# Two column chunks of a residual update handed to GpSimd at two stage changes of a fused two-block kernel

## The edit

GpSimd updates chunks 2 and 3 of the first half at both seams: it scales the products by the inverse root in place, then adds them to h, ahead of its low parts. VectorE updates chunks 0 and 1 of each half in `added`; chunks 2 and 3 of the second half move into its turn, behind the rests k = 1 and k = 3. A gain product goes ahead of `total(q, 1)`. ScalarE's first rounding is split: 512 columns ahead of the last Square, 1536 behind the root. Its second moves from k = 4 to k = 8 of the turn at the first seam. Fillers are 1 and 6 in place of 14 and 3, and 8 in place of 18; the second seam transposes one half after the other. Also in the diff: one semaphore is shared where there were two, and later counts are renumbered.

```diff
-            def lo(n, s, added):
-
-                pool.wait_ge(add_done, added)
+            def lo(n, s):
+
                 pool.wait_ge(hi_ready, n + s + 1)
                 pool.tensor_tensor(wlo[:, s, :], raw[:, s, :], whi[:, s, :], ALU.subtract).then_inc(lo_pool, 1)
 
-            lo(C, 0, 8)
-            lo(C, 1, 8)
+            def add_rest(q):
+
+                pool.wait_ge(inverse_ready, q + 1)
+                pool.wait_ge(post_done, 8 * q + NC)
+                for c in (2, 3):
+                    at = tmp[:, 0, c * BANK:(c + 1) * BANK]
+                    own.mark(pool.tensor_scalar(at, at, st[:, RS:RS + 1], None, ALU.mult))
+                for c in (2, 3):
+                    hc = h[:, 0, c * BANK:(c + 1) * BANK]
+                    own.wait(pool, 3 - c)
+                    pool.tensor_tensor(hc, hc, tmp[:, 0, c * BANK:(c + 1) * BANK], ALU.add).then_inc(rest_added, 1)
+
+            add_rest(0)
+            lo(C, 0)
+            lo(C, 1)
             pool.wait_ge(post_done, 8)
             pool.dma_start(gB[:, :], norm_ffn_post.to_broadcast([P, D])).then_inc(gain_in, 16)
-            lo(ZV, 0, 16)
-            lo(ZV, 1, 16)
+            add_rest(1)
+            lo(ZV, 0)
+            lo(ZV, 1)
...
                 for b in range(TOK * NC):
+                    if b == TOK * NC - 1:
+                        a.wait_ge(mm_done, n - 1)
+                        a.wait_ge(raw_in[0], n * 4 + 16)
+                        fn(whi[:, 0, 0:BANK], raw[:, 0, 0:BANK], ACT.Copy)
                     if b < TOK * NC - 1:
                         a.wait_ge(tok_done, 7 * q + b + 1)
                     else:
...
                         a.wait_ge(var_ready, 3 + 2 * q + u + 1)
                         bias = st[:, BIAS2 + u:BIAS2 + u + 1] if q else st[:, EPS_AT:EPS_AT + 1]
                         root(st[:, SS + u:SS + u + 1], st[:, RT + u:RT + u + 1], 1.0 / D, bias)
-                hi(n, 0)
+                fn(whi[:, 0, BANK:D], raw[:, 0, BANK:D], ACT.Copy).then_inc(hi_ready, 1)
...
             def row_squares(q, t):
 
-                a.wait_ge(add_done, 8 * q + NC * (t + 1))
+                if t == 0:
+                    a.wait_ge(add_done, 6 * q + 2)
+                    a.wait_ge(rest_added, 2 * q + 2)
+                else:
+                    a.wait_ge(add_done, 6 * q + 6)
...
-            turn(1, V_FPRE, 0, C, {4: 1})
+            turn(1, V_FPRE, 0, C, {8: 1})
...
+            def row_update(t, c):
+
+                hc = h[:, t, c * BANK:(c + 1) * BANK]
+                V.scalar_tensor_tensor(out=hc, in0=tmp[:, t, c * BANK:(c + 1) * BANK], scalar=st[:, RS + t:RS + t + 1],
+                                       in1=hc, op0=ALU.mult, op1=ALU.add).then_inc(add_done, 1)
+
             def post(q, gain):
...
                 def added(t):
                     v.wait_ge(root_ready, 2 + 4 * q + t + 1)
-                    own.mark(V.reciprocal(st[:, RS + t:RS + t + 1], st[:, RT + t:RT + t + 1]))
-                    own.wait(v)
+                    if t == 0:
+                        V.reciprocal(st[:, RS:RS + 1], st[:, RT:RT + 1]).then_inc(inverse_ready, 1)
+                        v.wait_ge(inverse_ready, q + 1)
+                    else:
+                        own.mark(V.reciprocal(st[:, RS + t:RS + t + 1], st[:, RT + t:RT + t + 1]))
+                        own.wait(v)
                     v.wait_ge(post_done, 8 * q + NC * (t + 1))
-                    for c in range(NC):
-                        hc = h[:, t, c * BANK:(c + 1) * BANK]
-                        V.scalar_tensor_tensor(out=hc, in0=tmp[:, t, c * BANK:(c + 1) * BANK], scalar=st[:, RS + t:RS + t + 1],
-                                               in1=hc, op0=ALU.mult, op1=ALU.add).then_inc(add_done, 1)
+                    row_update(t, 0)
+                    row_update(t, 1)
 
                 v.wait_ge(gain_in, gain)
                 for b in range(NC):
@@ -1631,8 +1659,8 @@
                 gained(NC)
                 gained(NC + 1)
                 added(0)
+                gained(NC + 2)
                 total(q, 1)
-                gained(NC + 2)
                 gained(NC + 3)
                 added(1)
...
+                    if k in (1, 3):
+                        row_update(1, 2 + k // 2)
...
             def turn_rows_of(q, i, bank, halves=range(TOK)):
 
                 for t in halves:
-                    pe.wait_ge(add_done, 8 * q + NC * t + (NC if t == 0 else i // 2 + 1))
+                    if t == 0 and i >= 4:
+                        pe.wait_ge(rest_added, 2 * q + i // 2 - 1)
+                    else:
+                        pe.wait_ge(add_done, 6 * q + 2 * t + i // 2 + 1)
...
-            keep_clock(1, 14)
+            keep_clock(1, 1)
             for i in range(3):
                 turn_rows_of(0, i, 0, (0,))
-            keep_clock(1, 3)
+            keep_clock(1, 6)
             turn_rows_of(0, 3, 0, (0,))
...
-            keep_clock(2, 18)
-            pe.wait_ge(add_done, 8 + NC + 1)
+            keep_clock(2, 8)
+            pe.wait_ge(post_done, 16)
             for i in range(4):
-                turn_rows_of(1, i, 4)
+                turn_rows_of(1, i, 4, (0,))
+            for i in range(4):
+                turn_rows_of(1, i, 4, (1,))
```

More of the change, by code:

```diff
@@ L275, in build_program @@
         ws_in = sem("ws_in")
-        bs_in = sem("bs_in")
         wr_in = sem("wr_in")
@@ L329, in build_program @@
         post_done = sem("post_done")
+        inverse_ready = sem("inverse_ready")
+        rest_added = sem("rest_added")
         feat_half = sem("feat_half")
@@ L413, in build_program @@
         z_scale = sem("z_scale")
-        act_own = sem("act_own")
         dve_own = sem("dve_own")
@@ L617, in _ @@
             pool.dma_start(bsB[:, :, :].rearrange("p h i -> p (h i)"),
-                           sgu_b_s_2.rearrange("l h i -> l (h i)").to_broadcast([P, HEADS * SBLK])).then_inc(bs_in, 16)
+                           sgu_b_s_2.rearrange("l h i -> l (h i)").to_broadcast([P, HEADS * SBLK])).then_inc(bias_in, 16)
             pool.dma_start(brow[:, 0:GROUPS], b_router_group_2.to_broadcast([P, GROUPS])).then_inc(bias_in, 16)
@@ L707, in _ @@
                 for q in range(NC):
-                    pool.wait_ge(add_done, 16 + t * NC + q + 1)
+                    pool.wait_ge(add_done, 12 + t * NC + q + 1)
                     pool.tensor_tensor(tmp[:, t, q * BANK:(q + 1) * BANK], h[:, t, q * BANK:(q + 1) * BANK],
@@ L744, in _ @@
         def _(a):
-            own = Tally(act_own)
             fn = nc.scalar.activation
@@ L1176, in row_square @@
             def row_square(t, c):
-                a.wait_ge(add_done, 16 + t * NC + c + 1)
+                a.wait_ge(add_done, 12 + t * NC + c + 1)
                 fn(row_scr[:, (t * NC + c) * BANK:(t * NC + c + 1) * BANK], h[:, t, c * BANK:(c + 1) * BANK], ACT.Square,
@@ L1831, in _ @@
             v.wait_ge(spat_done, 1)
-            v.wait_ge(bs_in, 16)
+            v.wait_ge(bias_in, 48)
             for b in range(4):
@@ L2029, in select @@
                     V.tensor_scalar(Sel[:, t, :], iota, slot[:, t, ds(jb, 1)], None, ALU.is_equal).then_inc(sel_ready, 1)
-            v.wait_ge(bias_in, 32)
+            v.wait_ge(bias_in, 48)
             v.wait_ge(rscale_ready, 2)
@@ L2781, in turn_tokens @@
             def turn_tokens(t, c):
-                pe.wait_ge(add_done, 16 + t * NC + c + 1)
+                pe.wait_ge(add_done, 12 + t * NC + c + 1)
                 for k in range(4):
```

## The computation

```python
def rms_norm(x, g):
    xf = x.astype(jnp.float32)
    y = xf * lax.rsqrt(jnp.mean(xf * xf, axis=-1, keepdims=True) + RMS_EPS)
    return (y * g.astype(jnp.float32)).astype(x.dtype)
...
    u = rms_norm(h, norm_mix_pre[i])
    u = conformer_conv(u, ...)                                              # ends in u @ w_out
    h = h + rms_norm(u, norm_mix_post[i])                                   # first seam
    u = swiglu(rms_norm(h, norm_ffn_pre[i]), ffn_w_gate[i], ffn_w_up[i], ffn_w_down[i])
    h = h + rms_norm(u, norm_ffn_post[i])                                   # second seam
    return h[:, N_META:]
...
# second block: opens with rms_norm_2(h, norm_mix_g[l]) @ w_in[l], ends in a mixture of experts
```

## The kernel as it stood

| what | number |
|---|---|
| time, median of 3 | 2244.0 us |
| span of the profiled execution | 2241.6 us |
| PE busy | 2220.0 us, 99% |
| DVE, ACT, POOL busy | 1607.6, 1209.5, 253.7 us |
| chain that ended last | PE 90%, DVE 5%, issue 2%, ACT 1% |
| last Square of the first seam (ACT L994) | from 329.28, 0.60 us |
| row sum of the second half there (DVE L1659) | at 330.73 |
| fillers there (PE L2619) | 28 records from 329.08, 3.29 us |

### Its profile

How to read it: one execution, slowest core, us unless ns; L and a number is a source line. 1 busy time by engine, 2 the same in 40 slices (tenths; PEclk the granted TensorE clock), 3 DMA queues, 4 the chain that set the end, 5 groups by cost and what they waited for, 6 DMA issues and landing times.

```text
span 2241.6 us, 34451 instructions
## 1 busy us (share of the span) xinstructions
PE 2220.0 (99%) x11978; PEld 1921.4 (86%) x11978; DVE 1607.6 (72%) x1941; ACT 1209.5 (54%) x1245; POOL 253.7 (11%) x118
## 2 busy tenths in 40 slices
PE   9999999999999999999999999999999999999998
PEld 8999788888888888888888888888887888888886
DVE  3999875555555554444587665567568899999997
ACT  4445555444444444434553454444456788787886
POOL 5998101000000000000100010000010000101001
PEclk9999999999999999999999999999999999999999
DMA  8665457666666655555567676655558999999995
GB/s 225 198 172 168 150 169 198 189 189 189 189 188 187 187 187 187 194 199 187 186 188 208 169 191 190 189 180 190 193 202 326 382 374 367 377 372 392 364 384 238
DMA packets 446407, 516.41 MB, mean 230 GB/s; under 512 B 13003, under 2 KB 407923, under 8 KB 410355
## 3 DMA queue, kind: packets, MB, share of 16 engines
q1 hardware_dynamic: 443268, 502.21, 68.5%
q0 software_dynamic: 2800, 13.13, 1.5%
q10 hardware_dynamic: 272, 0.20, 0.0%
HBM read 514.45 MB, written 6.29 MB: 232 GB/s over the span
## 4 chain that ended last, share of the span: by engine, by line
PE 90%; DVE 5%; issue 2%; ACT 1%; DVEq 1%; POOL 0%; POOLq 0%; ACTq 0%
PE ps L2649 27%; PE ps L2527 16%; PE ps L2654 14%; PE ps L2879 10%; PE ps L2896 7%; PE ps L2884 5%; DVE ps L1485 3%; PE ps L2723 2%; PE ps L2401 1%; PE ps L2402 1%; PE ps L2421 1%; PE ps L2540 1%; ACT whi L754 1%; PE ps L2337 1%; PE ps L2584 1%
## 5 line engine op out<-in xcount | busy, mean ns | idle before, releaser
L754 ACT ACTIVATE whi<-raw 128x2048 fp32r<-128x2048 f32 x286 | 547.1, 1913 | 317.9 <-PE ps L2527 183.7
L1372 DVE TENSOR_TENSOR wlo<-raw,whi 128x2048 fp32r<-128x2048 f32 x244 | 558.5, 2289 | 169.3 <-ACT whi L754 169.2
L2649 PE MATMUL ps<-xT,whi 128*128 128x512 f32 x2528 | 604.8, 391 | 0.1
L2649 PEld LDWEIGHTS ps<-xT,whi 128*128 128x128 f32 x2528 | 464.2, 188 | 89.8 <-issue 0.2
L2654 PEld LDWEIGHTS ps<-xT,wlo 128*128 128x128 f32 x2528 | 325.1, 191 | 13.5 <-DVE wlo L1372 0.6
L2654 PE MATMUL ps<-xT,wlo 128*128 128x256 f32 x2528 | 329.3, 283 | 0.2 <-DVE wlo L1372 0.2
L1040 ACT ACTIVATE wk<-ps 128x256 f32<-128x256 f32 x184 | 68.8, 383 | 479.6 <-PE ps L2654 479.4
L2527 PE MATMUL ps<-whi,act 128*128 128x512 f32 x1072 | 253.9, 389 | 0.0
L2527 PEld LDWEIGHTS ps<-whi,act 128*128 128x128 f32 x1072 | 201.2, 188 | 41.8
L1386 DVE TENSOR_TENSOR wlo<-raw,whi 128x2048 fp32r<-128x2048 f32 x94 | 214.0, 2287 | 3.7 <-ACT whi L762 3.3
L1701 DVE TENSOR_TENSOR wk<-ps,wk 128x256 f32<-128x256 f32 x184 | 77.8, 423 | 154.6 <-ACT wk L1040 153.1
(11 more groups left out here) (397 smaller groups left out, 2785.3 us busy)
## 6 DMA issues: line engine op xcount, KB each, us to landing
raw<-in_w_in SPq DMA_DIRECT2D x72, 1024.0 KB, 5.5
raw<-in_w_exp_up SPq DMA_DIRECT2D x56, 1024.0 KB, 7.3
raw<-in_ffn_w_gate SPq DMA_DIRECT2D x44, 1024.0 KB, 5.6
raw<-in_ffn_w_up SPq DMA_DIRECT2D x44, 1024.0 KB, 5.6
raw<-in_ffn_w_down SPq DMA_DIRECT2D x44, 1024.0 KB, 4.7
raw<-in_w_exp_gate SPq DMA_DIRECT2D x40, 1024.0 KB, 6.2
raw<-in_conv_w_in SPq DMA_DIRECT2D x32, 1024.0 KB, 6.1
more_raw<-in_w_exp_down SPq DMA_DIRECT2D x32, 1024.0 KB, 7.5
```

Source lines behind the costliest of these rows:

```text
L754: fn(whi[:, s % 2, :], raw[:, s % RING, :], ACT.Copy).then_inc(hi_ready, 1)
L1372: V.tensor_tensor(wlo[:, s % 2, :], raw[:, s % RING, :], whi[:, s % 2, :], ALU.subtract).then_inc(lo_ready, 1)
L2649: mm(out_at, whi[:, s % 2, at:at + P], moving, start=(k == 0), stop=False)
```

## Forecast, written ahead of the run

The prediction took a chain across engines at two seams, not one busy engine, as the bound. Gains of 1.7 us and 1.3 us sum to 3.0 us, 2244.0 to 2241.0 us, range 2239.4 to 2243.2.

## Measured

The kernel needs nearly the same time, 0.14% more.

The changed kernel takes 2245.52 us (median of 20 runs, 2244.69 to 2247.65) against 2243.03 us for the kernel before (20 runs, 2241.21 to 2245.52): a ratio of 1.0014, 95% interval 1.0008 to 1.0019. It is slower, by 2.5 us.

The account below looks back on a forecast made before the run.

Parts of the forecast that it names:

- the step that failed: Both seams: VectorE's updates of h, 0.685 us each; with two given to GpSimd the first seam's second half starts near 331.1.
- GpSimd's four operations: First seam: an estimated 4.6 us for four on 512 columns, ending near 333, before transposes want them at about 335.
- The slower end that was named: Both seams: GpSimd's four operations take twice as long, transposes wait, two moved updates delay VectorE; the kernel takes 2246 us.
- The first half of the chain: ScalarE's roundings of xT start near 332.7, not 334.16; second-seam products start from about 1075.7 instead of 1077.07.
- the gain of the second seam: Second seam: products 1.3 us earlier; TensorE is busy 12.93 of 13.00 us from there, so the gain should reach the end.
- The clock: Behind the second seam: TensorE runs at a granted clock of 1.00.
- The 1.7 us of the first seam: First seam: dense products that begin at 340.54 should begin near 338.8, a gain of 1.7 us.

## Afterwards

### Why the prediction was wrong

It forecast 2241.0 us, 3.0 us faster than 2244.0; the kernel became 2.5 us slower (2243.03 to 2245.52 us), above the stated range's end of 2243.2. Point by point:

- **The main cause: the step that failed was an update that was priced at its duration alone.** An update is VectorE's instruction that adds 512 columns of the normalised result to the hidden state h. The prediction counted each as 0.685 us wherever it stands, and asked of GpSimd only whether it would be ready in time. The change takes away GpSimd's wait for the updates of h and moves two of those updates later, so that the last one meets GpSimd's subtraction of 2048 columns (the low part of a weight panel). It then takes 4.25 us at the first seam, TensorE idles 3.83 us behind it, and the seam loses 3.54 us instead of gaining 1.7. With GpSimd's subtraction put back behind that update at this seam alone, the update took 0.73 us and the kernel 2239.42 us, against 2242.95 for the kernel before. With the same overlap made in the kernel before, without the change, four updates at the first seam took 11.25 us instead of 2.74 and the kernel 15.5 us more.
- **The mechanism.** The update reads two operands from SBUF, and beside a GpSimd instruction that reads two as well it stands until that instruction ends. The held updates ended 0.54 to 0.56 us behind the recorded end of the GpSimd instruction, whatever its length: they took 4.25 us beside a subtraction of 2048 columns, 1.76 beside an addition of 512, and 0.98 beside the same subtraction cut into pieces of 512. VectorE's other operations of the seam, which take one operand from PSUM, were not held: ten of those that make the rests of the transposed h took 4.00 us together beside the next GpSimd subtraction, 0.40 us each. The Trainium skill, page "SBUF — State Buffer", section "Who interferes with whom", states this rule of two SBUF inputs. The runs agree with it, by the numbers just given. In the kernel before the rows gave a hint: GpSimd idled until VectorE's update of h was done, at both seams, though its data did not need it.
- **GpSimd's four operations were mis-sized.** They were put at 4.6 us, from 9.14 us for 4096 columns; they took 6.73 us (3.68 for the two scalings, 3.05 for the two additions). The cheaper-looking scaling by one scalar was the dearer one: the shortest took 1.56 us for 512 columns, the shortest addition 1.36. They were still done before a transpose had to wait for them.
- **The slower end that was named came near by chance.** The prediction's way to 2246 us was that GpSimd's four operations take twice as long, that transposes wait for them, and that the two updates moved later delay VectorE. The operations took 1.5 times as long and no transpose waited for them. The moved updates did delay VectorE, but by the collision, which was not named.
- **The first half of the chain was right.** ScalarE's roundings of the transposed h were to start 1.5 us earlier at the first seam; they start 331.73 − 328.24 = 3.49 us behind the first filler, before 334.16 − 329.08 = 5.08: 1.6 us earlier. At the second seam TensorE's products were to come 1.3 us earlier and came 1.20 us earlier.
- **That the gain of the second seam reaches the end was wrong.** TensorE was full there before, and the prediction took that to mean that nothing else would come to bind. With the first products earlier, the next ones wait 0.48 us for GpSimd's low part, and 0.44 us are left of 1.20. With the subtraction in four pieces, slower together, that wait was 1.36 us and the seam fell 0.46 us behind the kernel before.
- **The clock.** The prediction counted on a granted clock of 1.00 behind the second seam, and there it held. Behind the idle time at the first seam it was 0.76 over 7.0 us, and the 18 product records took 4.76 us instead of 4.36.
- **The 1.7 us of the first seam were too much even without the last update's collision.** With GpSimd's subtraction put back behind that update the seam gained 0.86 us, with a clock of 0.53 in one stretch. With the subtraction in four pieces it gained 1.29 us, and the clock stayed at 1.00. In both, as in the changed kernel, GpSimd's additions still held an update: the second half's first two took 2.43 us instead of about 1.4, and TensorE waited 1.02 us for the second. What this costs by itself was not measured.

The sums from the traces, 3.1 us lost with the change and 15.5 with the overlap alone, agree with the times: 2.5 us (interval 1.8 to 4.3) and 15.5. With GpSimd's subtraction put back behind the last update the trace gives 0.86 + 0.42 = 1.3 us won, the runs 3.5, with an interval of 1.1 to 5.2; the run that was traced took 2241.43 us itself, 1.5 less than the kernel before. Not separated by a run: what the moved panel rounding and the split of ScalarE's first rounding are worth alone.

### What to carry to other kernels

Before moving work between VectorE and GpSimd, list which VectorE instructions read two SBUF operands and which long GpSimd instruction they can meet; an operation of 0.7 us can then take as long as that instruction (here 5 us). A wait that the data does not need may be what keeps the two apart, so ask what it guards before it is dropped, and if they have to overlap, cut the GpSimd work into short instructions or give the VectorE operation an operand in PSUM. When one engine's start moves earlier, look for the next producer in line (here GpSimd's low part) before the gain is carried to the end.

### What was not expected of the hardware

- A GpSimd instruction and a VectorE update delay each other in both directions: the 2048-column subtraction took 4.99 to 5.08 us in the changed kernel, 4.55 to 4.62 in the kernel before, and 4.60 on average (9.19 for two) where it was put back behind the update.
- GpSimd's scaling by a per-partition scalar took 1.56 to 2.12 us for 512 columns, its subtraction of one block from another 1.27 to 1.75 us for as many.
- GpSimd's scaling, which reads one block and a scalar for each partition, held the updates less than its additions and subtractions did. Beside it two updates took 1.85 us together in the changed kernel and were over at 329.09, while the scaling is recorded to 329.43. The next update began 0.54 us before the recorded end of the second scaling and took 0.75 us, so it was not held. The Trainium skill, page "SBUF — State Buffer", section "SBUF: two separate sides", says that the ports are kept for the whole instruction. The additions and subtractions agree with that, the scalings as recorded do not; how much of a scaling holds VectorE is not settled by these runs.
- The clock fell to 0.53 over 3.6 us in the trace with GpSimd's subtraction put back behind the last update, and stayed at 1.00 in the trace with the subtraction in pieces, though TensorE's records ahead of it are much the same in both: one filler, the transposes, six fillers, and waits of up to 1.02 us. Why it fell in one and not in the other is open. The run behind the first trace took 2241.43 us at a mean granted clock of 0.995; nine of its ten fellows took 2239.11 to 2240.38 us at 0.996 or 0.997, so the fall may not belong to them. No trace shows one of those.
